# Output units begun inside attention, and MLP units side by side, in a hybrid attention block on eight cores

## What was changed

The diff does the following.

- Attention: the weights of output units 0 to 4 and the attention output are split inside the loop over FoX groups, a high part in one group and its low part at a later pair of groups. The last head's output is split in two halves. TensorE computes pieces 0 to 6 (of 8) of output units 0 to 2 beside the last three rounds of the loop, and their last pieces behind it. The raw buffers are refilled with units 6 to 9 from inside attention.
- FoX maxima of the last block: 2 heads in place of 4 are made in the front, and the other 12 tiles are spread over the groups two apart.
- Front: the windowed heads begin at quarter 20 in place of 14; the split of the next block's x runs in chunks 3 to 7 (numbered from 0) in place of 1 to 6; the load of the next block is issued at the end of a chunk in place of its start; the first keys are copied by ScalarE and VectorE in place of two DMAs.
- Output and MLP: all PSUM banks are one tensor, so a bank can be kept across the two program blocks. The first three MLP units are computed piece by piece side by side. The sums of squares take the last two tiles directly. The roots, the final copies, the final adds and the stores are reordered, and the stores use two queues.

The core of the diff:

```diff
+OUT_BEGUN, OUT_SPLIT, OUT_LOADED = 3, 5, 10
+OUT_BANKS = (7, 4, 2)
+Y_BANKS = (0, 1, 5, 6)
+SUM_BANK = 3
...
-    FIRST_QUARTER, HEAD_QUARTERS = 14, 25
-    AT = {"R": (0,), "T": (4,), "C": (8,), "S": (12,), "O": (18,), "D": (22, 23, 24)}
...
+    AT = {"R": (0,), "T": (4,), "C": (8,), "S": (12,), "O": (18,), "D": (21, 23, 24)}
+    EARLY_HEADS = 2
...
-        STEPS[(END[p, "v1"] + 2) * QUARTERS + 1].append(("F", p, 0))
+        STEPS[(END[p, "v1"] + 2) * QUARTERS + 2].append(("F", p, 0))
         if p >= NOWN:
...
                 if p + 1 < NB:
                     at = START[p + 1] * QUARTERS + (9 if p == 1 else 1) + 2 * n
...
                 else:
                     continue
                 STEPS[at].append(("X", h, BLOCKS[p] * TB + t))
     FIRST_TOPS = LAST - 2
-    LATE_X = {g: (H // 2 + n // TB, BLOCKS[-1] * TB + n % TB) for n, g in enumerate((2, 3, 4, 8, 9, 10, 14, 15))}
-    SUMS_AT = LAST - 5
+    LATE_X = {(h - EARLY_HEADS) * PER_HEAD + 3 + 2 * t: (h, BLOCKS[-1] * TB + t) for h in range(EARLY_HEADS, H) for t in range(TB)}
+    SUMS_AT = LAST - 4
...
-        SPLITS = [(), (0,), (1, 2), (3,), (4,), (5,), (6, 7), ()]
+        SPLITS = [(), (), (), (0,), (1, 2), (3, 4), (5, 6), (7,)]
+        SQUARES = {p: 5 if p == NOWN + 1 else 1 for p in range(NOWN, NB)}
         SPLIT_AT = {}
-        for i in range(4):
-            SPLIT_AT[(START[1] + i) * QUARTERS + 1] = [(NOWN, 2 * i)]
-            SPLIT_AT[(START[1] + i) * QUARTERS + 3] = [(NOWN, 2 * i + 1)]
+        for k in range(KD):
+            SPLIT_AT[START[1] * QUARTERS + 1 + 3 * k // 2] = [(NOWN, k)]
...
-                def copy_last_keys():
-
-                    sp.dma_start(k_hl[0][0:HD, 0:BLK].bitcast(F32), k_hi[0:HD, SLOT[NB - 1], 0].bitcast(F32)).then_inc(fk_in[0][0], 16)
-                    sp.dma_start(k_hl[0][HD:P, 0:BLK].bitcast(F32), k_lo[0:HD, 0, 0].bitcast(F32)).then_inc(fk_in[0][0], 16)
...
+                    if n + 1 in START[NOWN:NB - 1]:
+                        load_block(START.index(n + 1) + 1)
...
+                    sp.wait_ge(out_w_lo, n - RAWS + 1)
+                    source = dram["w_out"][n] if n < KD else dram[("w_a", "w_g")[n - KD]][0]
+                    sp.dma_start(c["weights"][:, n - RAWS], source).then_inc(c["weights_in"][n - RAWS], 16)
 
...
+                    if p == NB - 1 and i == 0:
+                        act.wait_ge(v_done, NT)
+                        nc.scalar.activation(k_hl[0][0:HD, 0:BLK], k_st[0:HD, 0, 0], ACT.Copy).then_inc(first_keys, 1)
 
                 for s in range(LAST):
...
+                def out_weights_high(n):
+
+                    act.wait_ge(c["weights_in"][n], 16)
+                    if n:
+                        act.wait_ge(scored, 2 * PER_HEAD * (H - 1) if n == OUT_SPLIT - 1 else 1)
+                    nc.scalar.activation(c["out_parts"][n][0], c["weights"][:, n], ACT.Copy).then_inc(out_w_hi, 1)
+
+                def o_high(k):
+
+                    act.wait_ge(*((o_done, H) if k < H // 2 else (fox_o_done, 4 * (k - H // 2 + 1))))
+                    nc.scalar.activation(c["o_hi"][:, k], c["oT"][:, k], ACT.Copy).then_inc(o_hi_made, 1)
 
                 act.wait_ge(sums_done, NT + 2)
                 for g in range(NG):
...
                     if g >= PER_HEAD and g % PER_HEAD == 2:
                         copy_low(g // PER_HEAD - 1)
+                    if g in SPLIT_W:
+                        out_weights_high(SPLIT_W[g])
...
                 copy_low(H - 1)
-
-                act.wait_ge(c["weights_in"][0], 16)
-                nc.scalar.activation(c["first_parts"][:, 0], c["weights"][:, 0], ACT.Copy).then_inc(first_hi_done, 1)
+                for e in range(2):
+                    act.wait_ge(fox_o_done, 2 * H - 1 + e)
...
+                def out_weights_low(n):
+                    dve.wait_ge(out_w_hi, n + 1)
+                    hi, lo = c["out_parts"][n]
+                    nc.vector.tensor_tensor(lo, c["weights"][:, n], hi.bitcast(F32), ALU.subtract).then_inc(out_w_lo, 1)
+
+                def o_low(k, turn, cols=slice(0, Q)):
+                    dve.wait_ge(o_hi_made, turn + 1)
+                    nc.vector.tensor_tensor(c["o_lo"][:, k, cols], c["oT"][:, k, cols], c["o_hi"][:, k, cols].bitcast(F32), ALU.subtract).then_inc(o_lo_made, 1)
+
...
                             fox_low(g - 1)
+                        if g - 2 in SPLIT_W:
+                            out_weights_low(SPLIT_W[g - 2])
+                        if g - 2 in SPLIT_O:
+                            o_low(SPLIT_O[g - 2], O_ORDER.index(SPLIT_O[g - 2]))
...
-                dve.wait_ge(first_hi_done, 1)
-                nc.vector.tensor_tensor(c["first_parts"][:, 1], c["weights"][:, 0], c["first_parts"][:, 0].bitcast(F32), ALU.subtract)
+                for e in range(2):
+                    o_low(H - 1, H - 1 + e, slice(e * QC, (e + 1) * QC))
+                out_weights_low(OUT_SPLIT - 1)
...
+                def out_unit(n, k):
+
+                    if k == 0:
+                        pe.wait_ge(out_w_lo, n + 1)
+                        pe.wait_ge(*((col_done, H), (fox_exp_done, 2 * NG - 4), (fox_o_done, 2 * (H - 1)))[n])
+                    if n == 0:
+                        pe.wait_ge(o_lo_made, H - 1)
+                    if k == H - 1:
+                        pe.wait_ge(o_lo_made, H + 1)
+                    hi, lo = (tile.rearrange("p (k n) -> p k n", n=P)[:, k] for tile in c["out_parts"][n])
+                    three_passes(nc, ps[:, OUT_BANKS[n], 0:Q], hi, lo, c["o_hi"][:, k], c["o_lo"][:, k], k == 0, k == H - 1)
+
...
+                    if g < NG:
                         if q == 0 and h + 1 < H:
                             fox_tops(h + 1)
                         if g in LATE_X:
                             fox_late_rough(g)
-                    if g >= LAG:
-                        weigh(g - LAG)
+                    for n, k in BEGUN[{NG - 1: slice(0, 3), NG: slice(3, 6), NG + 1: slice(6, None)}.get(g, slice(0, 0))]:
+                        out_unit(n, k)
+                for n in range(OUT_BEGUN):
+                    out_unit(n, H - 1)
 
 
 def output_and_mlp(nc, c, dram, R1):
@@ -1603,12 +1667,9 @@
         m = Space(nc, ctx, "mlp")
         raw, w_in = c["weights"], c["weights_in"]
...
+        def store(queue, i, e):
+            queue.wait_ge(y_added, i + 1)
+            queue.dma_start(dram["out"][:, 2 * i:2 * i + 2, e * P:(e + 1) * P],
+                            x1[:, 2 * i:2 * i + 2, e * QC + HALO:(e + 1) * QC]).then_inc(stored, 16)
...
-                for k in range(0, KD, 2):
-                    nc.scalar.activation(o_hi[:, k:k + 2], c["oT"][:, k:k + 2], ACT.Copy).then_inc(o_hi_done, 1)
-                    if k < 4:
-                        highs(k // 2 + 2)
-                highs(PARTS - 1)
+                highs(PARTS)
                 for j in range(KD):
 
-                    act.wait_ge(unit_done, j + 1)
-                    nc.scalar.activation(square[:, j], ps[:, j % US, 0:Q], ACT.Square).then_inc(squared, 1)
-                    nc.scalar.activation(mix[:, j], ps[:, j % US, 0:Q], ACT.Copy, scale=c["gains"][:, KD + j:KD + j + 1]).then_inc(mixed, 1)
+                    if j >= OUT_BEGUN:
+                        act.wait_ge(unit_done, units(j))
+                    nc.scalar.activation(square[:, j], out_bank(j), ACT.Square).then_inc(squared, 1)
+                    nc.scalar.activation(mix[:, j], out_bank(j), ACT.Copy, scale=c["gains"][:, KD + j:KD + j + 1]).then_inc(mixed, 1)
                     highs(min(j + PARTS, KD + PARTS - 1))
+                root(0)
                 highs(KD + PARTS)
-                root(0)
-
+
+                act.wait_ge(summed, 1)
                 for k in range(KD):
                     act.wait_ge(added, k + 1)
                     nc.scalar.activation(h_hi[:, k], x1[:, k], ACT.Copy, scale=c["gains"][:, 2 * KD + k:2 * KD + k + 1]).then_inc(h_hi_done, 1)
-                for k in range(KD):
-
-                    act.wait_ge(gathered, max(k - 1, 1) if k % 2 == 0 else max(k - 1, 2))
                     nc.scalar.activation(square[:, k], x1[:, k], ACT.Square).then_inc(squared2, 1)
...
                     if i:
                         gelu(i - 1)
+                    if i == NF:
...
+                    if j == KD // 2:
+                        root(2)
+                    nc.scalar.activation(mix[:, j, 0:OWN], ps_y[j // 2][:, j % 2 * OWN:(j % 2 + 1) * OWN], ACT.Copy,
                                          scale=c["gains"][:, 3 * KD + j:3 * KD + j + 1]).then_inc(y_copied, 1)
-                root(2)
+                for i in range(KD // 2):
+                    store(act, i, 1)
...
+                def add_squares(turn, pair, ready, count, n=Q):
+
+                    dve.wait_ge(ready, count)
+                    if pair == 2:
+                        dve.wait_ge(gathered, 2 * turn + 1)
+                    elif turn:
+                        dve.wait_ge(summed, turn)
```

(97 more changed lines are left out.)

124 lines of the change are left out of this document (63 added, 61 removed).

## The computation

```python
h = rmsnorm(x, pre_attn_g)
proj = h @ w_in            # to 8 sliding-window heads and 8 forgetting ("FoX") heads of width 64
out_a = swa_sink_mixer(qa, ka, va, sinks, rel_table)   # window 128, chunks of 64
out_b = fox_mixer(qb, kb, vb, log_f)                   # causal, logit + F[t] - F[s]
mix = concatenate([out_a, out_b]) @ w_out
x = x + rmsnorm(mix, post_attn_g)
h = rmsnorm(x, pre_ffn_g)
u = h @ w_up                                           # 1024 -> 2 * 2816
c = conv_b + causal depthwise conv of u, width 3
y = (gelu(c[:, :2816]) * c[:, 2816:]) @ w_down
out = x + rmsnorm(y, post_ffn_g)
```

## The kernel as it stood

| what | value |
|---|---|
| median of 3 executions | 659.44 us (657.93 to 701.9) |
| the profiled execution's own time | 660.41 us |
| its span on the slowest core | 658.9 us (cores 649.6 to 658.9) |
| TensorE matmul busy | 599.3 us (91%) |
| VectorE busy | 445.8 us (68%) |
| ScalarE busy | 302.8 us (46%) |
| granted TensorE clock, per core | 0.962 to 0.970 |

### Profiler output for the unedited kernel

The page is one execution under the profiler, slowest core; times in us unless marked ns, Lnnn a source line. Parts: engine busy times, 40 slices in busy tenths (PEclk is TensorE's granted clock), DMA queues, the critical chain, the costliest instruction groups (busy, mean ns, idle before and its releaser), DMA issues. The chain is left out here.

```text
span 658.9 us, 14830 instructions; the slowest of 8 cores (649.6 to 658.9 us)
## 1 busy us (share of the span) xinstructions
PE 599.3 (91%) x4672; PEld 577.8 (88%) x4672; DVE 445.8 (68%) x877; ACT 302.8 (46%) x562; POOL 50.0 (8%) x113
## 2 busy tenths in 40 slices
PE   2999989899999999997999994968999999999990
PEld 2689989899999999896889994967999999999990
DVE  3794324565675776667578876657897777777755
ACT  4643223423243222112566675655665555665533
POOL 1034021110111110001000000000000000000000
PEclk9999989899999999899999998886999999999996
DMA  8949857344555452197858740841565555555302
GB/s 243 265 106 291 222 149 196 120 149 129 163 158 149 141 147 85 46 231 193 243 174 257 222 157 20 278 157 33 161 212 203 174 178 169 189 177 179 125 1 64
DMA packets 61459, 107.98 MB, mean 164 GB/s; under 512 B 5544, under 2 KB 43464, under 8 KB 59848
## 3 DMA queue, kind: packets, MB, share of 16 engines
q1 hardware_dynamic: 59208, 104.90, 53.6%
q10 hardware_dynamic: 2176, 2.13, 1.1%
HBM read 86.54 MB, written 20.35 MB: 162 GB/s over the span
## 5 line engine op out<-in xcount | busy, mean ns | idle before, releaser
L1356 PE MATMUL front_banks<-all_parts,front_x_room 128*128 128x256 f32 (+1 forms) x768 | 108.9, 292 | 0.0
L1356 PEld LDWEIGHTS front_banks<-all_parts,front_x_room 128*128 128x128 f32 x768 | 99.1, 192 | 0.4
L1706 ACT ACTIVATE all_parts<-all_raw 128x1024 fp32r<-128x1024 f32 x61 | 64.4, 1059 | 38.1 <-PE mlp_units L148 19.3
L1786 DVE TENSOR_TENSOR all_parts<-all_raw,all_parts 128x1024 fp32r<-128x1024 f32 x61 | 74.0, 1221 | 4.2 <-ACT all_parts L1706 4.2
L1168 DVE SCALAR_TENSOR_TENSOR attention_fox_top<-front_banks,front_negF,attention_fox_top 128x130 f32<-128x130 f32 (+1 forms) x120 | 48.6, 413 | 38.9 <-PE front_banks L1466 28.3
L146 PE MATMUL front_banks<-front_x_room,all_parts 128*128 128x256 f32 (+1 forms) x224 | 70.8, 316 | 0.0
L938 ACT ACTIVATE front_own_x<-front_banks,attention_negF 128x130 f32<-128x130 f32 (+1 forms) x128 | 49.8, 424 | 43.1 <-PE front_banks L1527 23.3
L148 PE MATMUL front_banks<-front_x_room,all_parts 128*128 128x256 f32 (+1 forms) x224 | 67.6, 302 | 0.0
L147 PE MATMUL front_banks<-front_x_room,all_parts 128*128 128x256 f32 (+1 forms) x224 | 67.6, 302 | 0.0
L146 PE MATMUL mlp_units<-mlp_h_hi,all_parts 128*128 128x260 f32 x192 | 56.4, 294 | 7.5 <-DVE mlp_h_lo L1821 7.0
L148 PE MATMUL mlp_units<-mlp_h_hi,all_parts 128*128 128x260 f32 x192 | 55.3, 288 | 0.0
(11 more groups left out here) (266 smaller groups left out, 1640.7 us busy)
## 6 DMA issues: line engine op xcount, KB each, us to landing
all_raw<-w_a SPq DMA_DIRECT2D x22, 512.0 KB, 4.6
all_raw<-w_g SPq DMA_DIRECT2D x22, 512.0 KB, 4.5
all_raw<-w_down SPq DMA_DIRECT2D x22, 512.0 KB, 3.9
v_parts<-all_first_parts SPq DMA_DIRECT2D x16, 512.0 KB, 4.0
all_parts<-v_parts SPq DMA_DIRECT2D x16, 512.0 KB, 6.7
all_parts<-k_parts SPq DMA_DIRECT2D x15, 512.0 KB, 4.8
all_raw<-w_own SPq DMA_DIRECT2D x14, 512.0 KB, 10.6
front_own_x<-xT SPq DMA_DIRECT2D x6, 1024.0 KB, 7.3
```

Source lines behind the costliest of these rows:

```text
L1356: i = nc.tensor.matmul(value_banks(n)[:, e, 0:cols.stop - cols.start], x[:, p % 2, k, t * P:(t + 1) * P], w[:, k, cols], start=first, stop ...
L1706: nc.scalar.activation(w_hi[n % PARTS], raw[:, n % RAWS], ACT.Copy).then_inc(w_hi_done, 1)
L1786: nc.vector.tensor_tensor(w_lo[n % PARTS], raw[:, n % RAWS], w_hi[n % PARTS].bitcast(F32), ALU.subtract).then_inc(w_lo_done, 1)
```

## On the chip

The changed kernel took 635.4 us (median of 4 executions, 633.5 to 636.4).

The account below looks back on a forecast made before the run. TensorE was taken to bound the kernel almost everywhere, with the change acting where it does not. From 659.4 us: -11 output wait, -3 gap before the MLP, -3 tail, +2.5 splits in attention, 0 front; 645 us, range 638 to 653.

Parts of the forecast that it names:

- the front: The stretch before the FoX groups: its rearrangement, taken with later maxima, was put at 0, give or take 2 us.
- the price of the splits in attention: Attention loop: five weight splits and seven output splits move in, with VectorE 79% busy; +2.5 us given back.
- The main cause: Wait before the output projection: 63 of 192 output matmuls begun early fill it and spare the half clock; -11 us.
- the change of program block: Between attention and the rest of the output projection: estimated to cost 1.5 us after the last nine early matmuls.
- The gap before the MLP: TensorE's 7.0 us wait for the split MLP input and the first MLP units behind it: together -3 us.
- the shorter path from the output to the MLP: Before the MLP: root ahead of a weight split, last squares straight to the sum; -1.5 of the 7.0 us.
- three MLP units side by side: First MLP units: nine matmuls per arriving piece instead of three, where the clock was 0.67; -1.5 us.
- The tail: Final norm to end: early function table, root ahead of four copies, merged adds, stores on two queues; -3 us.

## Afterwards

### Why the prediction was wrong in size

The forecast was 645 us, 638 to 653; measured were 635.4 us, down from 659.4 us. The direction was right, the gain was 24 us in place of 14, and the time lies 2.6 us below the range. The steps that failed most are the front, which was put at nothing, the steady part of the MLP, which was left out, and the price of the splits in attention, which was not there. The stretches below are means over the eight cores, whose mean end fell by 24.5 us.

**The main cause was foreseen.** It is that TensorE now multiplies for the output projection while the last FoX head is still being divided and split. TensorE had waited 7.9 us for the last head's output to be divided and split, and then ran 5.3 us at half clock. With 63 of 192 output matmuls begun ahead, the stretch from the last FoX product to the last output product fell from 33.9 to 21.4 us, 12.5 of the 24.5 us gained. It adds up: 7.6 us less waiting (7.9 to 0.3), 2.6 us for the half clock that no longer comes (half of 5.3), and 18 matmuls, 2.2 us, now ahead of the last FoX product. With all splits left where the change put them but the products held back behind the division, a wait of 4.8 us and 4.1 us of half clock came back, that stretch took 9.0 us more (30.4 us), and the kernel took 639.0 and 639.8 us beside 631.0 to 633.5 us for three other kernels on the same chip, each with one other small part put back. The 3.5 us that are left are put down to the earlier splits by difference. The forecast had 11 us here, more than its own parts give: 7.6 us of matmuls in the old wait and 2.8 us of clock, less 1.5 us for the change of program block, are 8.9 us. Its 1.5 us for the change of block, an estimate with no row behind it, was too high, as TensorE waited 0.3 us; and it did not count that the 18 matmuls would find room among the FoX groups. ScalarE's table load of 1.28 us, which stood behind the change of block on the path of the kernel before, is still there but no longer on the path. By the Trainium skill (ScalarE: Activation LUTs, What ACT_TABLE_LOAD costs) such a load is about 1,283 ns whatever the set; the trace agrees, with 1.28 us.

**The price in attention was the first step that failed.** The forecast gave back 2.5 us, because five weight splits and seven output splits moved into attention, where VectorE was 79% busy. The FoX stretch grew by 0.4 us, although it also took in 18 output products and 4 matmuls of the front, about 2.6 us of work. TensorE does pay a little: its waits for split probabilities rose from 1.5 to 2.2 us on the slowest cores. But the output matmuls fill waits of the last groups (without them the stretch was 0.5 us shorter, not 2.2), and spacing the late maxima gave 0.7 us: with the maxima close again the stretch was 99.8 in place of 99.1 us. What the splits cost by themselves was not tried. A busy share of 79% was no proof of a price.

**The front was the second step that failed, and the largest.** "0, give or take 2" measured -5.3 us (279.6 to 274.3). The kernel before had three waits there that the forecast did not price; on its core 5 they are:

```profile
PE front_banks L1393 <- DMA front_room<-q_parts: 2.3, 1, 2.3
PE front_banks L1447 <- DVE front_z L1097: 1.2, 1, 1.2
PE front_banks L1466 <- DVE attention_fox_top L1168: 1.5, 2, 1.3
```

They are the DMA of the queries (0 to 3.0 us, 1.8 us on the mean of the cores), the forget gates (1.2 us), and the FoX maxima. In the changed kernel the first two are gone and the third is 0.7 us, in three short waits. It adds up: the gaps of the stretch went from 6.6 to 2.8 us, the half clock from 4.3 to 1.7 us, which is worth half of that, 1.3 us, and 4 matmuls moved to the FoX groups, 0.5 us; together 5.6 us. Which edit removed what is known in part. With the windowed heads starting early again, and nothing else, the wait for the queries was back on six of eight cores (0.9 us on the mean) and the front 0.6 us longer; with the split of x early again, 1.5 us longer, by waits for the maxima that the kernel before did not have in that size; with both, and the forget step and the sums one quarter earlier, 3.1 us longer, with 0.9 us for the queries and 1.2 us for the forget gates; with the maxima alone as before, 1.7 us longer. The same front measured 272.5, 272.8 and 274.3 us in three kernels that differ only behind it, so these differences are rough. No one edit made the gain, and the costs of single edits do not add up to that of both (0.6 and 1.5, against 3.1 us). Why the DMA of the queries came late is not shown.

**The gap before the MLP came out near its sum, with a part mis-sized.** The forecast had -1.5 us for the shorter path from the output to the MLP and -1.5 us for three MLP units side by side; measured were -1.4 and -2.3 us. What side by side is worth in the changed kernel is more, 4.3 us: with the three units in turn the stretch took 31.4 in place of 27.1 us. In turn, TensorE has pauses between matmuls and was at 0.50 for 10.4 us, side by side for 4.6 us. The forecast counted matmuls per piece and left out that the clock comes back sooner. By the Trainium skill (TensorE: Matmul & The Clock Gate, What's actually happening) the clock has two levels and follows how busy TensorE has lately been; the trace agrees, as every stretch of its record is at 1.00 or 0.50, and from 424 to 428 us on core 0 it is at 1.00 with TensorE busy for all 4 us (units side by side) and at 0.50 with TensorE busy for 3.12 us (units in turn).

**The tail was over-sized.** The forecast had -3 us, for an early table load, a root ahead of four copies, merged adds and two store queues; from the last down-projection matmul to the end it was 16.4 us and is 15.2 us. On the slowest cores the last logarithm starts 3.0 us behind the last square in place of 4.2 us, and that is the table load of 1.28 us, which now starts at 613.35 us, beside the last products. The root's move ahead of four copies had little to win: in the kernel before the copies ended 0.2 us behind the mean that the logarithm needs. Now the logarithm starts 0.1 us behind that mean, which comes by VectorE's adds and TensorE's sum. Two store queues gave nothing to be seen: from the last add to the end it was 3.1 us and is 3.5 us.

**A term was missing.** From the zeroing to the last down-projection matmul, where TensorE has no gaps in either kernel, it took 166.7 us and takes 164.4 us, 2.3 us less. The forecast had nothing for it, and its cause stays open (see the last section).

Together: -12.5, +0.4, -5.3, -1.4, -2.3, -1.2, -2.3 make -24.6, the 24.5 us measured within rounding.

### What to carry to other kernels

Where an accumulation over many inputs waits for its last input, begin it with the inputs that are ready and keep the last piece for the end; count the half clock behind the old wait as part of the gain. Price every wait of the stretches that a change rearranges, also those of 1 or 2 us, and take back edits together as well as one by one: here two edits cost 0.6 and 1.5 us when taken back alone and, with two small ones, 3.1 us together, and one of them alone brought a wait that neither kernel had in that size. If several accumulations wait for the same arriving pieces, run them side by side: here that filled the pauses and brought the clock back sooner (4.6 us of half clock in place of 10.4 us).

### What the runs showed of the hardware that was not expected

The steady part of the MLP became 2.3 us shorter with the same matmuls and the clock at 1.00 in both. On core 0, from 500 to 590 us, the down-projection matmuls (256 columns) start 117.7 ns apart in the kernel before and 114.4 ns in the changed one, as means over the 24 matmuls of a unit; those of the up-projection (260 columns) 119.9 and 119.5 ns. For 528 down-projection matmuls 3.4 ns each are 1.8 us. In the windows it is 512 matmuls in the 60 us from 500 to 560 us (x505 before). All seven kernels with the changed layout have 164.4 us. What was changed for these matmuls is where their results lie in PSUM (banks 0, 1, 5 and 6 in place of four adjacent ones) and where the parts and the MLP input lie in SBUF; which of them matters, or whether something else does, was not tried.

Something new limits the slowest core of the changed kernel. The chain that ended last, in order of time, has there (start, us, and what ran):

```profile
408.76 10.39 DMA all_raw<-w_g
419.29 1.06 ACT all_parts L1772
420.45 1.06 DVE all_parts L1852
421.60 0.40 DVE mlp_mean L1872
```

A weight unit of 512 KB, issued only behind the loads of x and of the taps of the second block, took 10.4 us, against a median of 4.9 us for such loads in the kernel, and its split stands ahead of the norm on both engines. Core 4's gap before the MLP was 9.2 us, against 7.9 to 8.9 us on the others.
